# SSD heads: the context's part through a rank-two decay product, and the backward diagonal blocks added by GpSimd

### Which function is being tuned?

```python
def gated_linear_scan(q, k, v, log_a, s0):      # log_a is one number for each token and head here
    ...
        scores = jnp.einsum('bhik,bhjk->bhij', qc, kc) * rel[..., 0]
        o = (jnp.einsum('bhij,bhjv->bhiv', scores, vc)
             + jnp.einsum('bhik,bhkv->bhiv', qc * jnp.exp(g_cum), s))
        s = (s * jnp.exp(g_last)[:, :, 0, :, None]
             + jnp.einsum('bhjk,bhjv->bhkv', kc * jnp.exp(g_last - g_cum), vc))
...
def gla_ssd_features(h, init, ...):
    ...
    y, ss_f, ss_b = bidir_scan(ch, bh * dt[0], bh * dt[1], xh, log_a[0], log_a[1], init[2], init[3])
    y = y + xh * d_skip[None, :, None, None]
    y = y.transpose(0, 2, 1, 3).reshape(b, l, SSD_INNER) * jax.nn.silu(z)
...
            fc, st = gla_ssd_features(hc, zero_states_gla_ssd(bsz), *pa)
            fx, _ = gla_ssd_features(hx, st, *pa)
```

### Which lines change?

The states go. For the context keys against the latent queries a head now has a tile Dx, 128 x 1024, the product of two tiles: the decays, formed by TensorE from two rows for each direction (`context_decays`, a contraction over two), and cbx, the group's products of context keys and latent queries. VectorE multiplies them (`context_weights`), and `pair_products` takes Dx as its fifth and sixth block, behind the pair's weights. The adding of Db into Dm's diagonals goes from VectorE to GpSimd (`add_backward`), one head behind the masks. The diff is cut to its core; buffers, semaphores and bank numbers are left out.

```diff
+                    def add_backward(h):
+                        D, b = Dm[h % 4], Db[:, h % 2]
+                        pool.wait_ge(exp_done, h + 1)
+                        f, x = diagonals(D, DL, 4, LAT + P), diagonals(b, 0, 4, P)
+                        pool.tensor_tensor(f, f, x, ALU.add).then_inc(fb_done, 1)
+                        f, x = diagonals(D, DC, 2, CTX + P), diagonals(b, 4 * P, 2, P)
+                        pool.tensor_tensor(f, f, x, ALU.add).then_inc(fb_done, 1)
...
-                        pool.wait_ge(cb_exp, CB_EXP0 + h + 1)
-                        c, C = c_of(h), bct[:, 1, 0:LAT] if h < 8 else rdiag[:, 0:LAT]
...
-                        pool.tensor_tensor(c, c, C.unsqueeze(1).broadcast_to([P, 2, LAT]), ALU.mult).then_inc(cbeta_done, 1)
+                        if h:
+                            add_backward(h - 1)
...
+                    add_backward(SSD_HEADS - 1)
...
-                    for c in range(2):
-                        last = pe.transpose(out[:, c * P:c * P + P], B[:, LAT + c * P:LAT + c * P + P], ident[:])
+                    last = pe.matmul(out[:], B[:, LAT + (i - 5) * P:LAT + (i - 4) * P], C[:, 0:LAT], start=True, stop=True)
...
+                        if i == 3:
+                            group_piece(0, 6)
...
+                    elif m == 7 and i >= 2:
+                        context_decays(i - 2)
...
+            def context_decays(h):
+
+                at = 32 * (h % 4)
+                pe.wait_ge(rows_in[h % 2], ROWS_IN0 + 32 * (h // 2 + 1))
+                if h == 0:
+                    pe.wait_ge(evac, n0 + 7)
+                else:
+                    pe.wait_ge(cross_done, h)
+                if h == 8:
+                    pe.wait_ge(cb_put, 13)
+                for c in range(2):
+                    last = pe.matmul(bank(4 + c)[:], xrow[at:at + 2, c * P:c * P + P], xrow[at:at + 2, CTX:CTX + LAT],
+                                     start=True, stop=True)
+                last.then_inc(cross_mm, 1)
...
-            def states(p):
-
...
-                    last = pe.matmul(bank(5)[:, 0:2 * P], Btok[:, c], xal[:, c].rearrange("t d f -> t (d f)"),
-                                     start=c == 0, stop=c == 1)
-                last.then_inc(s_mm, 1)
...
-            def state_products(p):
...
-                pe.wait_ge(cbeta_done, 2 * p + 2)
-                pe.wait_ge(ss_put, p + 1)
+                pe.wait_ge(m_done, 2 * p + 2)
...
-                for k in range(2):
+                for c in range(6):
                     for f in range(2):
-                        last = pe.matmul(y[64 * f:64 * f + 64, 0:LAT], ssS[:, p % 2, k, 64 * f:64 * f + 64], c_of(2 * p + f)[:, k],
-                                         start=k == 0, stop=False)
-                last.then_inc(cb_read, 1)
-
-            def pair_products(p, between=None):
-
-                y = slot(p % 2)
-                pe.wait_ge(m_done, 2 * p + 2)
-                for c in range(4):
-                    for f in range(2):
-                        pe.matmul(y[64 * f:64 * f + 64, 0:LAT], xtok[:, p % 2, c, 64 * f:64 * f + 64],
-                                  Dm[(2 * p + f) % 4][:, c * LAT:c * LAT + LAT], start=False, stop=c == 3)
+                        h = 2 * p + f
+                        D = Dm[h % 4][:, c * LAT:c * LAT + LAT] if c < 4 else Dx[h % 4][:, (c - 4) * LAT:(c - 3) * LAT]
+                        pe.matmul(y[64 * f:64 * f + 64, 0:LAT], xtok[:, p % 2, c, 64 * f:64 * f + 64], D, start=c == 0, stop=c == 5)
                     if between and c == 1:
...
             for p in range(PAIRS):
-                state_products(p)
-                if p + 1 < PAIRS:
-                    states(p + 1)
...
                 if p == 3:
-                    for i in range(5):
+                    for i in range(6):
                         group_piece(1, i)
-                pair_products(p, first_sums if p + 1 == PAIRS else None)
-                if p + 2 < PAIRS:
+                elif p + 1 < PAIRS:
+                    context_decays(2 * p + 2)
+                if p == 1:
+                    x_transposes(2)
+                if p + 1 == PAIRS:
+                    pair_products(p, first_sums)
+                elif p == 3:
+                    pair_products(p)
+                    group_piece(1, 6)
+                    context_decays(8)
+                else:
+                    pair_products(p, lambda h=2 * p + 3: context_decays(h))
+                if p == 0:
+                    x_transposes(1)
+                elif p + 2 < PAIRS:
                     x_transposes(p + 2)
+                if p == 3:
+                    context_decays(9)
...
+            chain(act.activation(r_E[:], Grow[:, :, 0:LAT], ACT.Exp), r_ald)
+            for d in range(2):
+                act.dma_start(cross_d[:, d, 0:CTX], r_al[16 * d:16 * d + 16, d, :]).then_inc(g_out, 16)
+                act.dma_start(cross_d[:, d, CTX:CTX + LAT], r_E[16 * d:16 * d + 16, d, :]).then_inc(g_out, 16)
...
-                D, b, row = Dm[h % 4], Db[:, h % 2], rows[:, h % 2]
...
-                act.activation(c_of(h), row[:, :, 0:LAT], ACT.Exp).then_inc(cb_exp, 1)
...
-            group_copies(0)
-            key_token_copy(0)
+            for i in range(7):
+                group_copy(0, i)
+                if i in (2, 3, 4):
+                    decays_of(0, range(2 * i - 4, 2 * i - 2))
+                if i == 5:
+                    diagonal_decays(0)
             x_copies(0)
-            decays(0)
             decays(1)
             act.wait_ge(mm_done, segs["out1"][0])
+            decays(2)
             x_copies(1)
-            decays(2)
...
                     residual("out0", 0, 2, T, tiles=(5, 6))
-                dve.wait_ge(exp_done, h + 1)
-                f, x = diagonals(D, DL, 4, LAT + P), diagonals(b, 0, 4, P)
-                dve.tensor_tensor(f, f, x, ALU.add).then_inc(dve_own, 1)
-                f, x = diagonals(D, DC, 2, CTX + P), diagonals(b, 4 * P, 2, P)
-                chain.n[dve_own] += 1
-                chain(dve.tensor_tensor(f, f, x, ALU.add), fb_done)
-                dve.wait_ge(dve_own, chain.n[dve_own])
+                    context_weights(0)
+                elif h not in (0, 8):
+                    context_weights(h)
                 if h + 1 < SSD_HEADS:
                     exponents(h + 1)
-                if h % 2 and 1 < h < SSD_HEADS - 1:
-                    weighted_x(h // 2 + 1)
-                dve.wait_ge(cb_put, 12 if h >= 8 else 6)
+                dve.wait_ge(fb_done, 2 * h + 2)
+                dve.wait_ge(cb_put, 14 if h >= 8 else 7)
                 dve.tensor_tensor(D[:], D[:], cb[:], ALU.mult).then_inc(m_done, 1)
-
-            def weighted_x(p):
-                dve.wait_ge(xt_put, p + 1)
-                if p:
-                    dve.wait_ge(s_mm, p)
-                else:
-                    dve.wait_ge(mm_done, segs["out1"][0])
-                for d in range(2):
-                    w = al[:, d, :, 16 * d + 2 * p:16 * d + 2 * p + 2].unsqueeze(3).broadcast_to([P, 2, 2, 64])
-                    dve.tensor_tensor(xal[:, :, d].rearrange("p c (h f) -> p c h f", h=2),
-                                      xtok[:, p % 2, 4:6].rearrange("p c (h f) -> p c h f", h=2), w, ALU.mult).then_inc(xal_done, 1)
-
-            def state_copy(p):
-                dve.wait_ge(s_mm, p + 1)
-                if p >= 2:
-                    dve.wait_ge(cb_read, CB_READ0 + p - 1)
-                dve.tensor_copy(ssS[:, p % 2].rearrange("p d f -> p (d f)"), bank(5, 2 * P)).then_inc(ss_put, 1)
...
+                if h in (1, 8):
+                    context_weights(h)
+
+            def context_weights(h):
+                dve.wait_ge(cross_mm, h + 1)
+                if h >= 4:
+                    dve.wait_ge(y_mm, h // 2 - 1)
+                dve.tensor_tensor(Dx[h % 4][:], bank(4, 2 * LAT), cbx[:], ALU.mult).then_inc(cross_done, 1)
```

More of the change, by code:

```diff
@@ L342, in trunk @@
         Dm += [nc.alloc_sbuf_tensor_at(f"Dm{i}", [P, DM], F32, offset=act_hi_at + 4 * DM * (i - 2)) for i in (2, 3)]
-        xal = nc.alloc_sbuf_tensor_at("xal", [P, 2, 2, P], F32, offset=act_hi_at + 8 * DM)
-        ssS = nc.alloc_sbuf_tensor_at("ssS", [P, 2, 2, P], F32, offset=act_hi_at + 8 * DM + 2048)
+        Dx = [sb(f"Dx{i}", [P, 2 * LAT], offset=49152 + 8 * LAT * i) for i in range(2)]
+        Dx += [nc.alloc_sbuf_tensor_at(f"Dx{i}", [P, 2 * LAT], F32, offset=zst_at + 8 * LAT * (i - 2)) for i in (2, 3)]
+        cbx = nc.alloc_sbuf_tensor_at("cbx", [P, 2 * LAT], F32, offset=zst_at + 16 * LAT)
+        xrow = nc.alloc_sbuf_tensor_at("xrow", [P, CTX + LAT], F32, offset=zst_at + 24 * LAT)
+        r_E = nc.alloc_sbuf_tensor_at("r_E", [32, 2, LAT], F32, offset=zst_at)
+        cross_d = dram("cross_d", (SSD_HEADS, 2, CTX + LAT))
         Db = sb("Db", [P, 2, T], offset=30720)
         rows = sb("rows", [P, 2, 2, T], offset=36864)
[L347 to L352, removed]
```

(146 more changed lines are left out.)

### What does the profiler show before the change?

The page is one execution under the profiler, slowest core; times in us unless marked ns, Lnnn a source line. Parts: engine busy times, 40 slices in busy tenths (PEclk is TensorE's granted clock), DMA queues, the critical chain, the costliest instruction groups (busy, mean ns, idle before and its releaser), DMA issues.

```text
span 2588.0 us, 33059 instructions
## 1 busy us (share of the span) xinstructions
PE 2373.4 (92%) x11971; PEld 1866.6 (72%) x11971; DVE 1493.3 (58%) x2469; ACT 644.2 (25%) x1045; POOL 1096.7 (42%) x827
## 2 busy tenths in 40 slices
PE   6999999997765889999999989999998988999998
PEld 2888888886522778888888877886555456888886
DVE  3584586578578447987886736544365565211113
ACT  2202344432666131000000014224222301200001
POOL 2243343334477225544445343344310125566663
PEclk9999999998876989999999999999999998999998
DMA  6753342343421134444444322344333112333332
GB/s 236 224 177 96 96 141 86 113 169 122 148 86 55 41 55 120 110 114 115 129 114 114 91 64 96 123 132 140 103 112 98 37 58 82 85 94 98 98 93 69
DMA packets 389556, 280.35 MB, mean 108 GB/s; under 512 B 30818, under 2 KB 354844, under 8 KB 389436
## 3 DMA queue, kind: packets, MB, share of 16 engines
q1 hardware_dynamic: 333452, 201.22, 26.9%
q10 hardware_dynamic: 55984, 77.51, 8.8%
HBM read 236.91 MB, written 41.78 MB: 108 GB/s over the span
## 4 chain that ended last, share of the span: by engine, by line
PE 72%; DVE 16%; ACT 4%; issue 3%; POOL 2%; DMA 2%; ACTq 1%; SPq 0%; DVEq 0%; POOLq 0%
PE PS L857 46%; PE PS L1485 3%; PE PS L931 3%; PE PS L1328 3%; PE PS L1340 3%; DVE m_acc L2120 2%; PE PS L1437 2%; PE PS L1021 1%; DVE Gn L2275 1%; PE PS L786 1%; DVE stage L2238 1%; DVE Dm L2469 1%; PE PS L1185 1%; PE PS L802 1%; PE PS L1411 1%
## 5 line engine op out<-in xcount | busy, mean ns | idle before, releaser
L682 POOL TENSOR_TENSOR w_hi<-w_raw,ones 128x128 fp32r<-128x128 f32 x244 | 142.3, 583 | 1293.3 <-DMA w_raw<-in_ffn_w 462.7
L685 POOL TENSOR_TENSOR w_lo<-w_raw,w_hi 128x1024 fp32r<-128x1024 f32 (+1 forms) x244 | 596.0, 2443 | 20.4
L857 PE MATMUL PS<-act_hi,w_hi 128*128 128x512 f32 (+1 forms) x1824 | 541.0, 362 | 44.3 <-DVE act_lo L2197 17.9
L857 PE MATMUL PS<-act_hi,w_lo 128*128 128x512 f32 (+1 forms) x1824 | 524.9, 354 | 0.0
L857 PE MATMUL PS<-act_lo,w_hi 128*128 128x512 f32 (+1 forms) x1824 | 522.1, 352 | 0.0
L857 PEld LDWEIGHTS PS<-act_hi,w_hi 128*128 128x128 f32 x1824 | 297.2, 192 | 95.0 <-issue 46.5
L857 PEld LDWEIGHTS PS<-act_lo,w_hi 128*128 128x128 f32 x1824 | 296.2, 191 | 48.7
L857 PEld LDWEIGHTS PS<-act_hi,w_lo 128*128 128x128 f32 x1824 | 295.7, 191 | 47.5
L2140 DVE SCALAR_TENSOR_TENSOR mf_acc<-mf_ring,cs,mf_acc 128x128 f32<-128x128 f32 x784 | 289.4, 443 | 2.0
L683 POOL TENSOR_SCALAR w_hi<-w_raw 128x896 fp32r<-128x896 f32 (+1 forms) x244 | 248.0, 1017 | 0.0
L2417 DVE SCALAR_TENSOR_TENSOR xT<-PS,modv,xT 128x512 f32<-128x512 f32 (+1 forms) x120 | 74.6, 656 | 225.2 <-PE PS L857 197.0
(11 more groups left out here) (339 smaller groups left out, 3665.9 us busy)
## 6 DMA issues: line engine op xcount, KB each, us to landing
w_raw<-in_ffn_w SPq DMA_DIRECT2D x120, 512.0 KB, 4.1
mf_ring<-in_w_mod SPq DMA_DIRECT2D x56, 512.0 KB, 4.0
w_raw<-in_a_w_in SPq DMA_DIRECT2D x44, 512.0 KB, 4.1
proj<-stage ACTq DMA_DIRECT2D x44, 384.0 KB, 3.9
w_raw<-in_b_w_up SPq DMA_DIRECT2D x32, 512.0 KB, 4.6
m_ring<-in_w_mod SPq DMA_DIRECT2D x12, 1024.0 KB, 9.2
rows<-g_d SPq DMA_DIRECT2D x16, 768.0 KB, 5.1
m_raw<-in_w_mod SPq DMA_DIRECT2D x4, 2048.0 KB, 17.3
```

The lines of the kernel that those rows point to most:

```text
L682: pool.tensor_tensor(w_hi[:, s, 0], w_raw[:, s, 0], ones[:], ALU.mult)
L685: pool.tensor_tensor(w_lo[:, s, 0:kt], w_raw[:, s, 0:kt], w_hi[:, s, 0:kt].bitcast(F32), ALU.subtract).then_inc(w_split, 1)
L857: last = pe.matmul(to[:, c0:c1], w[:, s, k, :], x[:, k, c0:c1], start=k == 0 and w is w_hi and x is hi, stop=k == kt - 1 and w is w_lo)
```

### What were the times without the change?

| what | value |
|---|---|
| profiled execution | 2589.78 us, its span 2588.0 us |
| busy over the span | PE 2373.4 us, DVE 1493.3, POOL 1096.7, ACT 644.2 |
| 670 to 845 us, the stage of the heads | matmuls on Dm from 692.5 on, the last at 843.8 us |
| busy in 800 to 845 us | PE 29.14 us, DVE 37.45, ACT 23.40, POOL 27.81 |
| granted clock from 700 to 845 us | 0.72, 0.60, 0.73 and 0.70 in four stretches |
| scaling of tokens (xal, L2479), 16 instructions in the stage | 17.8 us |
| copy of states (ssS, L2486), 8 instructions | 3.3 us |
| adding of backward diagonals, 256 wide (L2462), 15 instructions | 13.7 us, 0.913 each |
| group product 128 x 512 (L1096), two records, at 643.47 us | 0.86 us |
| context part of a pair (L1191), eight records, at 824.69 us | 0.89 us |
| start of the output of pair 0 and of pair 7 | 700.78 and 844.26 us |

### What did the forecast say?

The prediction took a loop from one pair's products to the next pair's as the bound, no engine being full. 8 us gained over seven pairs and an about even start led to 2581 us, between 2560 and 2604.

### What happened to the run time?

Change in run time: +0.77%.

The changed kernel takes 2608.26 us (median of 10 runs, 2602.76 to 2620.11), against 2588.33 us for the kernel before in 10 runs: the ratio is 1.0077 with an interval from 1.0061 to 1.0093, so it is slower by 20 us. The profiled execution has a span of 2610.8 us, 22.8 more than before.

A forecast was written before the change was run, and what follows sets the result against it.

The forecast's parts named there:

- the gain of the loop, 8 us: From one pair's products to the next pair's: 1.2 us less than the mean of before, 8 us over seven pairs.
- A new loop of 19.3 us for a pair: Masks 2.5, additions 2.3, product 2.75, 24 records 8.6, two rank-two products 0.86 each, context part 0.9, plus hand-overs.
- the rank-two products of one head: Two TensorE products inside a pair's loop, 0.86 us each, priced like a group product.
- TensorE's whole part of a pair: In the loop: 24 records 8.6 us, one head's two rank-two products 0.86 each, and the context part 0.9.
- its rate, 0.357 us a record: TensorE's records in a pair: 24 instead of 16, 8.6 us at the rate of 5.72 for 16.
- the strongest way to slower: GpSimd's additions stretch and TensorE's low clock lengthens the loop's products: 22 us a pair, kernel 2601 us; slower overall 0.26.
- about even: At the start: about 4 us more in TensorE's busy stretch, set against pair 0's shorter waits.
- The relief that was to pay for this: At the start: pair 0 no longer waits for scaling, state and copy; no separate size given.
- The third step: Behind pair 7: the prediction names no change in time there.
- GpSimd's additions: In the loop behind the next head's masks: two additions, 768 elements, about 2.3 us.
- VectorE's product of 1024 elements: VectorE gets two of these for each pair, about 1.2 us each by the 2.75 us for 2560.

### Why was the prediction wrong?

The kernel was forecast 7 us faster (2581 us, 2560 to 2604) and is 20 us slower (2608.26 us).

**The main cause.** The rank-two products of the context's decays take TensorE's time in full, and those of the odd heads stand in the middle of a pair, where the chain runs through them. With only the odd heads' products moved behind the pair, the kernel took 2597.5 us: 10.8 of the 20 us come from that one place. The five steps from pair to pair that don't hold the change to the second group of heads then took 18.2 us each, against 20.4 in the change and 18.9 before. With all of the rank-two products cut to 64 of 512 columns it took 2593.5 us: 14.7 us hang on them together. In the changed kernel they fill 44.3 us of TensorE; the two products of one head, with a contraction over two, take 1.91 us at the best, where one group product with a contraction over 128 took 0.86 us. The Trainium skill, "TensorE: Matmul & The Clock Gate", section "Why this matters for your kernels", says that a single product with a contraction over 32 takes as long as one over 128; this trace agrees for a contraction over two, with 0.95 against 0.86 us.

The products are not the whole loss. With either of these two changes the stretch from the column transposes to the end of pair 7 is shorter than in the kernel before (202.9 and 198.2 us, against 204.2), and yet the kernels are 8 and 5 us slower than it. That rest lies behind pair 7, and its cause is not shown.

**The step that failed first: the gain of the loop, 8 us.** A new loop of 19.3 us for a pair was set against 20.5 us, a mean of before that holds the change of group (the products of the second group of heads, made between pair 2 and pair 4); the sum of 19.3 doesn't hold it. Like with like, the five steps without the change of group took 18.9 us before and 20.4 after, 7.3 us lost in all. The two steps with it went from 52.5 to 40.9 us, a gain that the sum didn't have. That the seven together became 4.3 us shorter is luck.

The term that was mis-sized in the loop is the rank-two products of one head: 1.7 us, by a group product from the projections, where the granted clock was 1.00. In the six pairs that hold them they took 1.9 to 3.7 us, 2.5 in the mean: 1.91 us at a granted clock of 1.00 and 3.71 at 0.50, the two levels of 2.4 and 1.2 GHz. TensorE's whole part of a pair, put at 11.2 us, came to 11.4 in the mean only because its 24 records took 8.0 us and not 8.6; single pairs took 9.9 to 14.4 us. Ahead of the pair of 9.92 us and the pair of 14.39 us before it TensorE did the same transposes and rank-two products, with idle times of 2.65 and 2.68 us before the faster and of 2.65 and 1.28 us before the slower. The forecast took its rate, 0.357 us a record, from a single pair; here the last 16 records show 0.224 and 0.382. It had named a low clock and 22 us for a pair as the strongest way to slower, with 2601 us; it gave that too small a chance.

**The second step: "about even" at the start.** From the column transposes to the end of pair 0 the kernel lost 9.6 us in the two traces. Two heads' rank-two products and a seventh group product were put at about 4 us there and took 4.7 (3.8 and 0.9); TensorE waited another 1.1 us for ScalarE's copies. The relief that was to pay for this, pair 0 no longer waiting for scaling, state and copy, was hardly there to be had. In the kernel before, TensorE stood 0.61 and 0.34 us for them ahead of pair 0 (start us, us, instruction, idle time before it and what ended it):

```profile
688.39 2.74 PE L1175 MATMUL PS<-Cb,ssS 128*64 128x512 f32 x8 [0.61 <-DVE ssS L2486]
691.47 1.13 PE L1160 MATMUL PS<-xal,Btok 128*128 128x256 f32 x4 [0.34 <-DVE xal L2479]
```

And behind the projections the rank-two products of two more heads stand ahead of pair 0 and in its middle, with 3.75 and 2.04 us, in the place of the states and state products of before (1.91, 2.74 and 1.13 us). Cutting the rank-two products gave 4.5 us of this stretch back. Two places of the order, put back by themselves, gave nothing (2611.9 us).

**The third step: nothing was put down behind pair 7.** That stretch took 13.0 us longer in the profiled execution; see below.

**What held.** The loop masks, additions, product, pair is the chain in the trace, and GpSimd's additions took 2.4 us of it, as put down. VectorE's product of 1024 elements took 1.22 us, as put down, though 2.75 us for 2560 give 1.10. A pair took 20.4 us over all seven steps, not 19.3.

**GpSimd's additions are not the cause.** Put back on VectorE they made the changed kernel slower still, 2621.9 us. The Trainium skill, "GPSIMD Engine Reference", section "Engine selection", advises VectorE for elementwise work, as GpSimd takes about twice as long with two inputs. The shortest additions of 512 agree, 1.26 us on GpSimd and 0.69 on VectorE; here GpSimd's place beside the chain of VectorE counted more than its rate. Only in the kernel with states, where GpSimd has the queries to multiply as well, did the move cost 8 us (2596.5 us).

**What stays open.** The stretch behind pair 7 took 13.0 us longer, and its instructions are those of before. In six profiled executions with the rank-two products it took 1751.2 to 1756.7 us, in the two with states 1743.8 and 1745.4 us, wherever the products or the additions stood. Just behind pair 7 TensorE's products ran at a lower granted clock (0.70 against 0.91 over the first 20 us), which cost 3.8 us on the chain: 7.16, 4.21 and 2.12 us where the kernel before shows 5.98, 2.38 and 1.33. Of this 1.8 us are left 1150 us later. The larger rest lies late in the second layer. View by stretch of the kernel after, 115 us of the second layer's heads; busy us of PE, PEld, DVE, ACT and POOL, then the granted clock, DMA share and GB/s:

```profile
2058.70:2173.70 115.00, 102.83 (x339) 65.48 (x339) 72.96 (x108) 16.15 (x27) 19.24 (x15) 0.91 0.18 54
```

The 115 us have a clock of 0.96 in the kernel before. One place in them can be read. On the chain there a VectorE addition takes 0.99 us in the kernel before (the first line) and 2.81 in the kernel after (the second):

```profile
2082.80 0.99 DVE mtmp L2714
2097.04 2.81 DVE mtmp L2701
```

In all six traces with the rank-two products this addition takes 2.80 us and GpSimd's 2.34 us of splitting a weight (w_lo) run beside it; in the two with states it takes 0.98 and 0.83 us and ends before that splitting begins. From the VectorE instruction two ahead of it (L2704 before, L2691 after) to the next VectorE step of the chain (L2754, L2741) it takes 15.5 to 17.2 us in the six and 13.0 and 11.2 in the two. So some microseconds of the rest go with GpSimd and VectorE meeting at this place. Why they meet there in one kernel and not in the other, and why a part with the same instructions is granted less clock, was not tried.

### What carries over to other kernels?

A product with a tiny contraction isn't small: price it by its columns, and price it at both levels of the clock that the stretch shows. A sum for the usual step of a loop has to be set against the usual steps of before, not against a mean that holds a special one. When a product is added to an engine inside a loop of several engines, ask where that engine stands idle in the loop, and put the product there; here one line moved was worth more than half of the loss. Whether an operation should change engine depends on what else that engine holds at that point: the same move cost 8 us in one form of this kernel and saved 13.6 us in the other.

### What did the runs show of the hardware that was not expected?

The same 28 long records and context part of a pair took 9.92 and 14.39 us in neighbouring pairs of one execution, and the slower had the shorter idle time ahead (3.9 us in two pieces, against 5.3). One VectorE addition of 512 columns took 0.83 and 0.98 us in two kernels and 2.80 us in six, where it ran beside GpSimd's splitting of a weight. Loads of two short rows (6 KB) took 4.70 us on the chain in one kernel, when masks and exponentials waited for them together with the large rows.
